# Seven block products in place of eight: the first block's gate and up projections on one Trainium2 core

## The chip, the cores and the metric

The kernel runs on one core of a Trainium2 chip. A core has a matrix engine (TensorE, PE in the profile), three engines for elementwise work (VectorE = DVE, ScalarE = ACT, GpSimd = POOL) and a queue (SyncE, SP) that starts transfers. The engines run their own instruction streams and meet at semaphores. Matmul results land in PSUM, everything else lies in SBUF. The metric is the device time of one execution in microseconds; lower is better.

## The reference

Two transformer models are computed on 512 tokens of width 1024. The first ("first block" here) has two layers, each of feed-forward, mixer and feed-forward; the second has one layer of another kind, and is not touched in what it computes. The part that matters is the feed-forward of the first block, run four times (two layers, two each), in float32:

```python
def swiglu(h, wg, wu, wd):
    return (jax.nn.silu(h @ wg) * (h @ wu)) @ wd

x = x + 0.5 * swiglu(rms_norm(x, ffn_norm_g[l, 0]), ffn_w_gate[l, 0], ffn_w_up[l, 0], ffn_w_down[l, 0])
```

Here `h` is 512 x 1024, gate `wg` and up `wu` are 1024 x 2816, down `wd` is 2816 x 1024. The 2816 hidden columns are 22 tiles of 128 (NF = 22), the 1024 inputs are 8 chunks of 128 (KD = 8).

## The kernel before

Values lie transposed: 128 channels on the partitions, 512 tokens (T) along the free axis. TensorE multiplies in a reduced float32 (fp32r), and each product is made of three: high part of the weight by high part of the data, high by low, low by high. So every 128x128 block of weight costs three matmuls of 512 columns. The high part is a rounding copy and the low part the difference to the original.

Weights pass through four slots (SLOTS = 4) of 128 x 1024 floats. For each slot SyncE loads `w_raw`, ScalarE writes `w_hi` (function `split`, line 919), GpSimd writes `w_lo` (line 874), and TensorE consumes it in 24 matmuls (`dense`, line 2163). A turn of four slots holds gate and up of hidden tile 2q, then gate and up of tile 2q+1. The hidden tiles come in three parts (PARTS) of 8, 8 and 6; behind each part stands the down projection of these tiles, 8 slots with one 128-row tile of the output each, added to `x_lat` on VectorE (line 1610).

In the feed-forward of the first block (`late_ffn`) the norm's factor per token is applied behind the product. For one hidden tile VectorE does four things: gate bank times `rstd` (line 1593), up bank times `rstd` (1597), product of the two (1600), low part of the result (1602). ScalarE does the SiLU (1002) and the high part (1005). Slot order and these few waits set the order of the work; there is no planner. The loop over the tiles is a hardware loop on each engine, and so is the one over the two layers.

Some waits that recur below: `slot_used` counts slots that TensorE is done with and lets ScalarE overwrite the high part; `hi_ready` lets GpSimd start a low part; `lo_ready` lets TensorE start a slot; `x_updated` counts finished rows of `x_lat`.

Of the kernel before, what the change touches and what calls it, by code (L numbers as in the profile page):

```python
# [63 lines left out]
SLOT_ENDS = (1, 3, LATE_ITEMS - 1)  # L64

# [122 lines left out]
def build(nc, a, out):  # L188
    ctx = ExitStack()
    with ctx:  # L190
# [18 lines left out]
        w_raw = put("w_raw", [P, SLOTS, SLOT])  # L209
        w_hi = put("w_hi", [P, SLOTS, SLOT], F32R)  # L210
# [149 lines left out]

        cond = over("cond", [P, KD, COND_M], (nc.sbuf_usable_end - 4 * KD * COND_M) // 32 * 32)
# [5 lines left out]
        ctx_rows = over("ctx_rows", [P, TCT, D], h_at)  # L367
        ctx_squares = over("ctx_squares", [P, KD, C], h_at + 4 * TCT * D)
        least = over("least", [P, P], normed_at + 4 * TC)
        end_squares = over("end_squares", [P, KD, T], h_at + 4 * KD * T)  # L370
# [49 lines left out]
        h_hi_ready = signal("h_hi_ready", (NORMS + 1) * KD)  # L420
        h_lo_ready = signal("h_lo_ready", (NORMS + 1) * KD, 2)
        scaled = signal("scaled", 4 * NF)
# [65 lines left out]
        cond_ready = sem("cond_ready")  # L488
# [6 lines left out]
        item_done_2 = sem("item_done_2")  # L495
        copied_2 = sem("copied_2")
        rotated_2 = sem("rotated_2")
        rot_read_2 = sem("rot_read_2")
        roped_2 = sem("roped_2")
# [44 lines left out]
        merge_sq = sem("merge_sq")  # L544
        merge_sum = sem("merge_sum")
        merge_std = sem("merge_std")
        merge_inv = sem("merge_inv")
        merge_normed = sem("merge_normed")
        merged = sem("merged")
        merge_hi = sem("merge_hi")  # L550
        merge_lo = sem("merge_lo")
# [16 lines left out]
        def mix_low(c):  # L568

            return mix_lo[0][:, c, :] if c < 2 else mix_lo[1][:, c - 2, :]  # L570

# [95 lines left out]
        def _(sp):  # L667
# [32 lines left out]
            def gate_and_up(turn, f, gate, up):  # L700
                for i in range(SLOTS):
                    load_slot(turn, i, slot_tile(i), (gate, up)[i % 2][:, :, bass.ds(f + i // 2 * P, P)])

            def ffn(layer, s, gate, up, down, done=0):

                for f0, nf in PARTS:
                    turn, _ = slot_of(layer, s)
                    with sp.Fori(done if f0 == 0 else 0, nf // 2) as it:
                        gate_and_up(turn + it, it * (2 * P) + f0 * P, gate, up)
# [95 lines left out]
            with sp.Fori(0, DEPTH) as layer:  # L805
                for j in range(2):
                    n = layer * 2 + j
                    ffn(layer, FFN_S0[j], ffn_gate[n], ffn_up[n], ffn_down[n])
                    if j == 0:
                        mixer(layer)  # L810
# [4 lines left out]
            sp.wait_ge(*x_updated(DEPTH - 1, FFN_Y0[1]))  # L815
# [27 lines left out]
            sp.wait_ge(roped_2, 2 * RET_H)  # L843
            sp.wait_ge(copied_2, N_2)
# [23 lines left out]
        def _(pool):  # L868
# [32 lines left out]
            per_layer, at_attention = LAYER_SLOTS // SLOTS, (OUT_S0 + SLOTS) // SLOTS  # L901
            for layer in range(DEPTH):
                with pool.Fori(0, at_attention) as it:
                    low(it + layer * per_layer)
                attention(layer)
                with pool.Fori(0, per_layer - at_attention) as it:
                    low(it + (layer * per_layer + at_attention))
            with pool.Fori(0, SLOTS_ALL // SLOTS - DEPTH * per_layer) as it:
                low(it + DEPTH * per_layer)
# [3 lines left out]
        def _(act):  # L913
# [7 lines left out]
            def square(layer, v, y, c, groups):  # L921
# [6 lines left out]
                last.then_inc(sq_ready.sem, 1)  # L928

# [62 lines left out]
            def late_ffn(layer, s, f, then):  # L992

                for part, (f0, nf) in enumerate(PARTS):
                    turn, _ = slot_of(layer, s + SLOTS)
                    with act.Fori(0, nf // 2) as it:
                        for i in range(2):
                            tile = it * 2 + (f + f0 + i)
                            split(turn + it, 2 * i)

                            act.wait_ge(*scaled(layer, it * 4 + (2 * (f + f0 + i) + 1)))
                            nc.scalar.activation(silu_1[:, i, :], silu_1[:, i, :], ACT.Silu).then_inc(silu_done.sem, 1)
                            split(turn + it, 2 * i + 1)
                            act.wait_ge(*gated_ready(layer, tile + 1))
                            nc.scalar.activation(a1_hi[:, bass.ds(it * 2 + i, 1), :], gated_1[:, i:i + 1, :],
                                                 ACT.Copy).then_inc(a_hi_ready.sem, 1)
                    s += 2 * nf
                    turn, _ = slot_of(layer, s + SLOTS)
                    if part < len(PARTS) - 1:
                        with act.Fori(0, KD // SLOTS) as it:  # L1010
                            for i in range(SLOTS):
                                split(turn + it, i)
                    else:

                        for c in range(KD):
                            split(turn + c // SLOTS, c % SLOTS)
                            if c:
# [1902 lines left out]
```

## Time and profile before

| quantity | value |
|---|---|
| three runs | 3766.74, 3767.45, 3774.50 us; median 3767.45 us |
| profiled execution | span 3773.9 us from first to last instruction; the slowest of the three runs took 3774.50 us |
| TensorE matmuls | busy 3591.6 us, 95% of the span, 18352 of them |
| TensorE weight loads | busy 2848.7 us (they overlap the matmuls) |
| VectorE | 1361.0 us, 36% |
| ScalarE | 1280.9 us, 34% |
| GpSimd | 1416.5 us, 38%; 1273.5 us of it are 516 low parts |
| DMA | 29% of 16 engines' time, 85 GB/s |
| mean granted TensorE clock | 0.973 of full speed |

How it is read. "Busy" is the union of the times in which an engine had an instruction running. A matmul's listed duration includes its way through the pipeline, so two consecutive ones overlap; what one costs in a dense stream is the distance between two starts. On the other engines a duration also holds the time in which an instruction, already started, is kept from its data. The views are: the page's summary; stretches ("windows") with the busy time of each engine; timelines, which list instructions by start time; groups of instructions by line, operation and shape; and the list of who waited for whom.

### The profile page before, as it was taken

What the parts mean: (1) busy time and instruction counts of PE and PEld (TensorE: products, weight loads), DVE (VectorE), ACT (ScalarE), POOL (GpSimd) and SP (SyncE); (2) the same over time, 40 slices, a digit from 0 to 9 for tenths busy, and PEclk for the clock granted to TensorE, in tenths of its full rate; (3) what the DMA queues carried; (4) which work ended last, traced back from release to release, by engine and by line L of the source; (5) the groups of instructions that cost most, each with busy time, mean ns of one, the idle gap of its engine ahead of it and who ended that gap; (6) DMA issues with size and microseconds to landing.
All of it is one profiled execution on the core that took longest, in us unless ns stands there. A gap on an engine that the chain in (4) does not pass through costs nothing. (4 is left out here: it accounts for less than half of the span.)

```text
span 3773.9 us, 50732 instructions
## 1 busy us (share of the span) xinstructions
PE 3591.6 (95%) x18352; PEld 2848.7 (75%) x18352; DVE 1361.0 (36%) x1928; ACT 1280.9 (34%) x2014; POOL 1416.5 (38%) x756
## 2 busy tenths in 40 slices
PE   7999999999999999999999998999998997879998
PEld 6888776688887888666688886888886874648886
DVE  4233645542325223645542336111115104561112
ACT  4222435542224223435542224212123234243223
POOL 4444333344444444333344442223232430024443
PEclk8999999999999999999999999999998998889999
DMA  4332443233323333333233332222212321013331
GB/s 133 96 99 84 99 119 113 85 90 98 97 84 101 96 99 89 100 113 107 85 95 100 95 99 63 64 64 61 66 52 61 89 77 52 1 45 93 96 95 61
DMA packets 569026, 322.34 MB, mean 85 GB/s; under 512 B 30266, under 2 KB 563360, under 8 KB 568480
## 3 DMA queue, kind: packets, MB, share of 16 engines
q1 hardware_dynamic: 568864, 320.22, 29.1%
q8 instruction: 97, 1.59, 0.2%
q14 instruction: 65, 0.53, 0.0%
HBM read 318.08 MB, written 2.10 MB: 85 GB/s over the span
## 5 line engine op out<-in xcount | busy, mean ns | idle before, releaser
L874 POOL TENSOR_TENSOR w_lo<-w_raw,w_hi 128x1024 fp32r<-128x1024 f32 x516 | 1273.5, 2468 | 2109.4 <-ACT w_hi L919 2109.4
L919 ACT ACTIVATE w_hi<-w_raw 128x1024 fp32r<-128x1024 f32 x516 | 546.8, 1060 | 1800.7 <-PE psum L2163 1685.8
L2163 PE MATMUL psum<-xg_hi,w_hi 128*128 128x512 f32 x1456 | 572.7, 393 | 12.2 <-DVE xg_lo L1485 10.4
L2163 PE MATMUL psum<-xg_hi,w_lo 128*128 128x512 f32 x1456 | 568.2, 390 | 0.0
L2163 PE MATMUL psum<-xg_lo,w_hi 128*128 128x512 f32 x1408 | 549.5, 390 | 0.0
L2163 PE MATMUL psum<-h_hi,w_hi 128*128 128x512 f32 x1248 | 504.3, 404 | 30.7 <-DVE h_ctx_lo L1534 21.6
L2163 PE MATMUL psum<-h_lo,w_hi 128*128 128x512 f32 x1248 | 491.1, 394 | 0.0
L2163 PE MATMUL psum<-h_hi,w_lo 128*128 128x512 f32 x1248 | 491.1, 393 | 0.0
L2163 PE MATMUL psum<-a_hi,w_hi 128*128 128x512 f32 x1232 | 433.0, 375 | 4.9 <-DVE a_lo L1602 4.2
L2163 PE MATMUL psum<-a_lo,w_hi 128*128 128x512 f32 x1232 | 432.7, 374 | 0.0
L2163 PE MATMUL psum<-a_hi,w_lo 128*128 128x512 f32 x1232 | 432.3, 374 | 0.0
L2163 PEld LDWEIGHTS psum<-xg_hi,w_hi 128*128 128x128 f32 x1456 | 274.5, 189 | 75.3 <-DVE xg_lo L1485 14.3
L2163 PEld LDWEIGHTS psum<-xg_hi,w_lo 128*128 128x128 f32 x1456 | 274.3, 188 | 57.5
L2163 PEld LDWEIGHTS psum<-h_hi,w_hi 128*128 128x128 f32 x1248 | 236.2, 189 | 103.9 <-issue 35.1
L2163 PEld LDWEIGHTS psum<-xg_lo,w_hi 128*128 128x128 f32 x1408 | 265.5, 189 | 55.9 <-issue 1.2
L2163 PEld LDWEIGHTS psum<-h_lo,w_hi 128*128 128x128 f32 x1248 | 236.9, 190 | 53.4 <-issue 4.8
L2163 PEld LDWEIGHTS psum<-h_hi,w_lo 128*128 128x128 f32 x1248 | 236.7, 190 | 50.9
L2163 PEld LDWEIGHTS psum<-a_hi,w_hi 128*128 128x128 f32 x1232 | 218.8, 188 | 49.4 <-DVE a_lo L1602 5.9
L2163 PEld LDWEIGHTS psum<-a_hi,w_lo 128*128 128x128 f32 x1232 | 219.2, 188 | 42.1
L2163 PEld LDWEIGHTS psum<-a_lo,w_hi 128*128 128x128 f32 x1232 | 219.1, 188 | 41.1
L1561 DVE TENSOR_TENSOR gated<-silu_g,psum 128x512 f32<-128x512 f32 x66 | 37.6, 597 | 487.1 <-ACT silu_g L972 487.1
L1597 DVE TENSOR_TENSOR gated<-psum,rstd 128x512 f32<-128x512 f32 x88 | 60.9, 692 | 420.6 <-PE psum L2163 420.6
(454 smaller groups left out, 4399.7 us busy)
## 6 DMA issues: line engine op xcount, KB each, us to landing
w_raw<-ffn_w SPq DMA_DIRECT2D x120, 512.0 KB, 3.8
w_raw<-ffn_w_gate SPq DMA_DIRECT2D x88, 512.0 KB, 3.8
w_raw<-ffn_w_up SPq DMA_DIRECT2D x88, 512.0 KB, 3.8
ada_raw<-ada_w SPq DMA_DIRECT2D x72, 512.0 KB, 4.5
w_raw<-ffn_w_down SPq DMA_DIRECT2D x64, 512.0 KB, 4.1
w_raw<-w_in SPq DMA_DIRECT2D x60, 512.0 KB, 3.8
w_raw<-ffn_w_down SPq DMA_DIRECT2D x32, 384.0 KB, 3.4
w_raw<-w_out SPq DMA_DIRECT2D x24, 512.0 KB, 4.0
```

The costliest lines, as they stand in the source:

```text
L874: nc.gpsimd.tensor_tensor(w_lo[:, i, :], w_raw[:, i, :], w_hi[:, i, :].bitcast(F32), ALU.subtract).then_inc(lo_ready, 1)
L919: nc.scalar.activation(w_hi[:, pos, :], w_raw[:, pos, :], ACT.Copy).then_inc(hi_ready, 1)
L1561: last = nc.vector.tensor_tensor(gated[:, i, o:o + n], silu_g[:, i, o:o + n], up, ALU.mult)
L1597: nc.vector.tensor_tensor(gated_1[:, i, :], psum[:, 3 * i + 1, :], rstd[:, 0:T], ALU.mult).then_inc(scaled.sem, 1)
L2163: last = nc.tensor.matmul(dst, w[:, pos, k * P:(k + 1) * P], rhs[g][r](k0 + k), start=k == 0 and m == 0, stop=k == nk - 1 and m == 2)
```

## The change

Gate and up of the first block's four feed-forwards are now computed for two hidden tiles at a time as a 2 x 2 block product: two tiles of rows (hidden), two halves of the inputs (4 chunks each, HALF_K = 4), two halves of the tokens (256 each, HALF_T). Seven products of half size stand in place of eight. They need sums of weight blocks, sums of data blocks and sums of the results.

- A unit is the gate (or the up) of two hidden tiles. Its weights are a set of seven blocks of 128 x 512 (`set_hi`, `set_lo`): four of the original and three sums. TensorE does 7 x 4 x 3 = 84 matmuls of 256 columns (`product`) where it did 2 x 24 = 48 of 512 columns. Two sets take turns: gate units use set 0, up units set 1.
- For each unit VectorE makes four sums of raw weights (`set_sums_of`, `set_last_sum`) and the low part of the last block (`set_last_low`); ScalarE makes three high parts of 1024 columns and one of 512; GpSimd makes three low parts of 1024 columns (`set_low`), the third behind VectorE's low part.
- VectorE puts the seven products together in `joined`: the first copied from PSUM, the rest added or multiplied, nine instructions a unit.
- The data blocks `b1`, `b2`, `t1` to `t4` with their high and low parts are made for every chunk once a feed-forward (`b_high`, `b_low`) in place of `xg_high`, `xg_low`.
- The down projection keeps its matmuls and reads its weights from the set's memory.
- The loop over the layers is written out on ScalarE, VectorE and TensorE, and so are the loops over pairs on ScalarE and VectorE. Some semaphores are merged, some buffers moved.

VectorE, one hidden tile of the feed-forward before (lines 1593 to 1602, then the next tile):

```order
L1593 TENSOR_TENSOR silu_87<-psum,rstd 128x512
L1597 TENSOR_TENSOR gated_88<-psum,rstd 128x512
L1600 TENSOR_TENSOR gated_88<-gated_88,silu_87 128x512
L1602 TENSOR_TENSOR a_lo<-gated_88,a_hi 128x512
L1593 TENSOR_TENSOR silu_87<-psum,rstd 128x512
```

VectorE, one up unit of the changed kernel and the three sums before it, in the middle of a part (`gated_173` is `gated_1`, `silu_172` is `silu_1`, `set_lo_178` the low parts of set 0):

```order
L1668 SCALAR_TENSOR_TENSOR set_sums<-w_raw 128x512
L1669 TENSOR_TENSOR w_raw<-w_raw 128x512
L1671 SCALAR_TENSOR_TENSOR set_sums<-set_sums,w_raw 128x512
L1803 COPY gated_173<-psum 128x256
L1806 TENSOR_TENSOR gated_173<-psum,gated_173 128x256
L1808 TENSOR_TENSOR gated_173<-psum,gated_173 128x256
L1678 TENSOR_TENSOR w_raw<-w_raw,set_sums 128x512
L1812 TENSOR_TENSOR gated_173<-psum,gated_173 128x256
L1853 TENSOR_TENSOR silu_172<-silu_172,rstd 128x1024
L1815 TENSOR_TENSOR gated_173<-psum,silu_172 128x256
L1682 TENSOR_TENSOR set_lo_178<-w_raw,set_hi_176 128x512
L1818 TENSOR_TENSOR gated_173<-psum,gated_173 128x256
```

The unit goes on with L1820 (from PSUM, 256), L1822 (256) and L1824 (512), both with SBUF operands alone. In place of four instructions a tile there are fifteen a unit, and in gate units the low part L1794 (1024 columns) of the pair before stands where L1853 stands here.

GpSimd, one turn of four slots before:

```order
L874 TENSOR_TENSOR w_lo<-w_raw,w_hi 128x1024
L873 REGISTER_ALU
L874 TENSOR_TENSOR w_lo<-w_raw,w_hi 128x1024
L873 REGISTER_ALU
L874 TENSOR_TENSOR w_lo<-w_raw,w_hi 128x1024
```

GpSimd, the same place of the changed kernel, the gate's set (178) and the start of the up's (179):

```order
L928 TENSOR_TENSOR set_lo_178<-w_raw,set_hi_176 128x1024
L929 REGISTER_ALU
L930 TENSOR_TENSOR set_lo_178<-set_sums,set_hi_176 128x1024
L932 REGISTER_ALU
L934 ISA
L935 TENSOR_TENSOR set_lo_178<-w_raw,set_hi_176 128x1024
L927 REGISTER_ALU
L928 TENSOR_TENSOR set_lo_179<-w_raw,set_hi_177 128x1024
```

A turn had four low parts and now has six, and the third of each set waits (L934) for an instruction of VectorE.

The diff, cut to its core:

```diff
+            def set_low(turn, g, r):
+                hi, lo = set_hi[r], set_lo[r]
+                pool.wait_ge(*set_hi_ready(*g(3, 1)))
+                nc.gpsimd.tensor_tensor(lo[:, 0:SLOT], w_raw[:, 2 * r, :], hi[:, 0:SLOT].bitcast(F32), ALU.subtract).then_inc(set_lo_ready.sem, 1)
+                pool.wait_ge(*set_hi_ready(*g(3, 2)))
+                nc.gpsimd.tensor_tensor(lo[:, SLOT:2 * SLOT].rearrange("p (a n) -> p a n", a=2), set_sums, ...).then_inc(set_lo_ready.sem, 1)
+                pool.wait_ge(*set_hi_ready(*g(3, 3)))
+                pool.wait_ge(*last_lo_ready(*g(1, 1)))
+                nc.gpsimd.tensor_tensor(lo[:, 2 * SLOT:3 * SLOT], w_raw[:, 2 * r + 1, :], hi[:, 2 * SLOT:3 * SLOT].bitcast(F32), ALU.subtract).then_inc(lo_ready, 2)
...
+            def set_high(turn, g, r, free=(2, 2, 2), steps=range(3)):
+                hi = set_hi[r]
+                for step in steps:
+                    act.wait_ge(slot_used, turn * SLOTS + (2 * r + free[step]))
+                    if step == 0:
+                        act.wait_ge(slot_loaded[2 * r], turn * 16 + 16)
+                        nc.scalar.activation(hi[:, 0:SLOT], w_raw[:, 2 * r, :], ACT.Copy).then_inc(set_hi_ready.sem, 1)
+                    elif step == 1:
+                        act.wait_ge(*set_sum(*g(4, 3)))
...
+                        up = gate_unit(layer, j, 2 * q, 1, 0)
+                        set_high(turn, up, 1)
...
+                        set_last_high(up, 1)
...
+                            set_high(turn, gate, 0)
...
+                        act.wait_ge(*scaled(layer, j * (NF // 2) + q + 1))
+                        nc.scalar.activation(silu_1[:], silu_1[:], ACT.Silu).then_inc(silu_done.sem, 2)
...
+            def set_sums_of(turn, g, r):
+                first, second = w_raw[:, 2 * r, :], w_raw[:, 2 * r + 1, :]
...
+                dve.wait_ge(*set_lo_ready(*g(2, 0)))
+                nc.vector.scalar_tensor_tensor(set_sums[:, 0, :], second[:, 0:half], -1.0, second[:, half:SLOT], ALU.mult, ALU.subtract).then_inc(set_sum.sem, 1)
+                nc.vector.tensor_tensor(second[:, 0:half], first[:, 0:half], second[:, 0:half], ALU.subtract).then_inc(set_sum.sem, 1)
...
+                nc.vector.scalar_tensor_tensor(set_sums[:, 1, :], set_sums[:, 0, :], -1.0, first[:, 0:half], ALU.mult, ALU.subtract).then_inc(set_sum.sem, 1)
+            def set_last_sum(g, r):
+                last = w_raw[:, 2 * r, SLOT // 2:SLOT]
+                dve.wait_ge(*set_lo_ready(*g(2, 1)))
...
+                nc.vector.tensor_tensor(last, last, set_sums[:, 1, :], ALU.subtract).then_inc(set_sum.sem, 1)
...
+                        joined(turn, gate, 0, silu_1, (root, root), during_gate, (scaled.sem, 1))
+                        if q < pairs[-1]:
+                            set_sums_of(turn + 1, next_gate, 0)
...
+                        joined(turn, up, 1, gated_1, (silu_1[:, 0, :], silu_1[:, 1, :]), during_up, (gated_ready.sem, 2))
...
+                def unit(turn, r, g, first=False):
...
+                    pe.wait_ge(*combined(*g(7, -7)))
+                    pe.wait_ge(*set_lo_ready(*g(2, 1)))
+                    product(r, 0, whole[:, every], b1_hi, b1_lo, every, before=blocks(1, 2)).then_inc(product_done.sem, 1)
+                    pe.wait_ge(*set_lo_ready(*g(2, 2)))
+                    product(r, 2, w_part[:, every], t1_hi, t1_lo, every, before=blocks(2, 2))
+                    product(r, 3, w_part[:, HALF_T:T], t2_hi, t2_lo, every, onto=True, ...).then_inc(product_done.sem, 1)
...
+                    pe.wait_ge(lo_ready, turn * SLOTS + (SLOTS + 2 * r + 2))
+                    product(r, 4, z_part[:, every], t3_hi, t3_lo, every, ...).then_inc(product_done.sem, 1)
+                    pe.wait_ge(*combined(*g(7, 1)))
+                    product(r, 1, whole[:, every], b2_hi, b2_lo, every, onto=True).then_inc(product_done.sem, 1)
+                    pe.wait_ge(*combined(*g(7, 3)))
+                    product(r, 6, w_part[:, every], b2_hi, b2_lo, slice(HALF_T, T), onto=True).then_inc(product_done.sem, 1)
+                    pe.wait_ge(*combined(*g(7, 4)))
+                    product(r, 5, z_part[:, every], t4_hi, t4_lo, every, onto=True, ...).then_inc(slot_used, 2)
...
-            with pe.Fori(0, DEPTH) as layer:
+            for layer in range(DEPTH):
```

`joined` counts in `combined`: 1 is the copy L1803, 3 is L1808, 4 is L1812 (behind the last weight sum L1678), 7 is L1820.

## Rows read from the trace of the kernel before

**Rows 1.** The page, busy time of each engine.
```profile
PE 3591.6 (95%) x18352; PEld 2848.7 (75%) x18352; DVE 1361.0 (36%) x1928; ACT 1280.9 (34%) x2014; POOL 1416.5 (38%) x756
```
**Rows 2.** Stretches: length, busy us (instructions) by engine, granted clock, DMA.
```profile
300.00:387.00 87.00, 85.96 (x380) 70.83 (x379) 36.30 (x36) 29.48 (x37) 42.49 (x18) 1.00 0.31 90
387.00:430.00 43.00, 38.50 (x144) 27.37 (x143) 30.13 (x31) 19.80 (x29) 13.35 (x6) 0.92 0.43 90
3110.00:3140.00 30.00, 21.04 (x56) 9.82 (x55) 16.41 (x18) 17.07 (x26) 0.00 (x0) 0.87 0.31 80
```
**Rows 3.** Timeline of TensorE, 512 columns: first and last of 20.
```profile
299.65 0.39 PE L2163 MATMUL psum<-xg_hi,w_lo 128*128 128x512 f32 x1
...
303.95 0.39 PE L2163 MATMUL psum<-xg_hi,w_hi 128*128 128x512 f32 x1
```
**Rows 4.** Timeline of VectorE, one hidden tile and the next one's start.
```profile
302.79 0.69 DVE L1593 TENSOR_TENSOR silu<-psum,rstd 128x512 f32<-128x512 f32 x1 [4.75 <-PE psum L2163]
...
309.15 0.69 DVE L1600 TENSOR_TENSOR gated<-gated,silu 128x512 f32<-128x512 f32 x1
310.77 1.87 DVE L1602 TENSOR_TENSOR a_lo<-gated,a_hi 128x512 f32 x1 [0.94 <-ACT a_hi L1005]
313.67 0.69 DVE L1593 TENSOR_TENSOR silu<-psum,rstd 128x512 f32<-128x512 f32 x1 [1.03 <-PE psum L2163]
```
**Rows 5.** Timeline of TensorE, 256 columns alone: first and last of 21.
```profile
3012.76 0.28 PE L2625 MATMUL psum<-w_hi,h_ctx_hi 128*128 128x256 f32 x1
...
3015.16 0.28 PE L2625 MATMUL psum<-w_hi,h_ctx_lo 128*128 128x256 f32 x1
```
**Rows 6.** Timeline of GpSimd, the low parts beside rows 4.
```profile
303.93 2.39 POOL L874 TENSOR_TENSOR w_lo<-w_raw,w_hi 128x1024 fp32r<-128x1024 f32 x1 [3.05 <-ACT w_hi L919]
309.37 2.73 POOL L874 TENSOR_TENSOR w_lo<-w_raw,w_hi 128x1024 fp32r<-128x1024 f32 x1 [3.04 <-ACT w_hi L919]
```
**Rows 7.** Timelines of VectorE and of GpSimd in the mixer.
```profile
504.04 0.69 DVE L1627 TENSOR_TENSOR rope_in<-rope_in,rope 128x512 f32<-128x512 f32 x1 [3.70 <-PE psum L2274]
504.65 0.68 DVE L1628 TENSOR_TENSOR normed<-psum,rope 128x512 f32<-128x512 f32 x1
505.37 2.18 DVE L1633 TENSOR_TENSOR q_diff<-rope_in,normed 128x512 f32<-128x512 f32 x1
...
504.31 2.68 POOL L874 TENSOR_TENSOR w_lo<-w_raw,w_hi 128x1024 fp32r<-128x1024 f32 x1 [5.85 <-ACT w_hi L919]
```
**Rows 8.** Timelines at the program's start, where both engines have work waiting.
```profile
28.14 2.85 DVE L1485 SCALAR_TENSOR_TENSOR xg_lo<-x_lat,next_gains,xg_hi 128x512 fp32r<-128x512 f32 x1
27.63 2.82 POOL L874 TENSOR_TENSOR w_lo<-w_raw,w_hi 128x1024 fp32r<-128x1024 f32 x1
...
30.92 2.84 DVE L1485 SCALAR_TENSOR_TENSOR xg_lo<-x_lat,next_gains,xg_hi 128x512 fp32r<-128x512 f32 x1
30.41 2.81 POOL L874 TENSOR_TENSOR w_lo<-w_raw,w_hi 128x1024 fp32r<-128x1024 f32 x1
```
**Rows 9.** Groups by line and shape: busy us, mean ns, idle before.
```profile
L919 ACT ACTIVATE w_hi<-w_raw 128x1024 fp32r<-128x1024 f32 x516 | 546.8, 1060 | 1800.7 <-PE psum L2163 1685.8 <-PE psum L2625 51.6 <-PE psum L2405 29.3
L1602 DVE TENSOR_TENSOR a_lo<-gated,a_hi 128x512 f32 x88 | 164.7, 1871 | 82.5 <-ACT a_hi L1005 82.5
L1561 DVE TENSOR_TENSOR gated<-silu_g,psum 128x256 f32<-128x256 f32 x22 | 9.1, 414 | 0.0
L2065 DVE TENSOR_TENSOR factors<-factors,gq 128x1024 f32<-128x1024 f32 x8 | 9.8, 1224 | 20.5 <-ACT factors L1409 20.5
```
**Rows 10.** Timeline of VectorE, last part of a feed-forward's down projection.
```profile
396.57 0.68 DVE L1479 TENSOR_TENSOR rstd<-rstd,squares 128x512 f32<-128x512 f32 x1
397.17 0.68 DVE L1610 SCALAR_TENSOR_TENSOR x_lat<-psum,x_lat 128x512 f32<-128x512 f32 x1
398.34 2.39 DVE L1485 SCALAR_TENSOR_TENSOR mix_lo<-x_lat,layer_gains,xg_hi 128x512 fp32r<-128x512 f32 x1 [0.50 <-ACT xg_hi L933]
```
**Rows 11.** Waits of TensorE: us in total, times, longest.
```profile
PE psum L2148 <- DVE rstd L1479: 15.0, 4, 5.5
PE psum L2163 <- DVE xg_lo L1485: 10.4, 5, 7.5
```

More of the change, by code:

```diff
@@ L570, in mix_low, with gate_unit @@
             return mix_lo[0][:, c, :] if c < 2 else mix_lo[1][:, c - 2, :]
+        def gate_unit(layer, j, f0, r, it):
+            first = j * NF + f0 + r
+            return lambda each, n: (layer, it * (2 * each) + (first * each + n))
         LAT = [(0, 0, T)]
@@ new lines, in down_low, with late_ffn @@
+            def down_low(turn):
+                for i in range(SLOTS):
+                    at = slice(i % 2 * SLOT, (i % 2 + 1) * SLOT)
+                    pool.wait_ge(hi_ready, turn * SLOTS + (i + 1))
+                    nc.gpsimd.tensor_tensor(set_lo[i // 2][:, at], w_raw[:, i, :], set_hi[i // 2][:, at].bitcast(F32), ALU.subtract).then_inc(lo_ready, 1)
+            def late_ffn(layer, j, s):
+                for f0, nf in PARTS:
+                    turn, _ = slot_of(layer, s)
+                    with pool.Fori(0, nf // 2) as it:
+                        for r in range(2):
+                            set_low(turn + it, gate_unit(layer, j, f0, r, it), r)
+                    s += 2 * nf
+                    turn, _ = slot_of(layer, s)
+                    with pool.Fori(0, KD // SLOTS) as it:
+                        down_low(turn + it)
+                    s += KD
@@ L990, in ffn @@
                     s += KD
-            def late_ffn(layer, s, f, then):
-                for part, (f0, nf) in enumerate(PARTS):
[L995 to L1017, printed above, removed]
-                                then(c - 1)
-                    s += KD
@@ L1138, in mixer_projections @@
                 act.wait_ge(*cmp_kv_done(layer, 1))
+                act.wait_ge(*lam_step(layer, 3))
                 for g in range(NSA_G):
@@ L2205, in ffn, with product @@
                     y += KD
-            def late_ffn(layer, v, s, f, y):
-                def gate_and_up(turn, tile, i, first=False):
-                    pe.wait_ge(*gated_ready(layer, tile - 1))
-                    for u in range(2):
-                        pe.wait_ge(lo_ready, turn * SLOTS + (SLOTS + 2 * i + u + 1))
-                        dense(2 * i + u, 0, KD, [xg], [psum[:, 3 * i + u, :]], rows_ready(layer, v + 1 if v else 0) if first and u == 0 else None).then_inc(slot_used, 1)
-                        if first and u == 0:
-                            norm_sums(layer, v, [(0, T)], 5)
+            def product(r, block, dst, hi, lo, cols, onto=False, before=None):
+                for k in range(HALF_K):
+                    if before is not None:
+                        before(k)
+                    at = slice(block * (SLOT // 2) + k * P, block * (SLOT // 2) + (k + 1) * P)
+                    for m, (w, x) in enumerate(((set_hi, hi), (set_hi, lo), (set_lo, hi))):
+                        last = nc.tensor.matmul(dst, w[r][:, at], x[:, k, cols], start=not onto and k == 0 and m == 0, stop=k == HALF_K - 1 and m == 2,
+                                                skip_group_check=True)
+                return last
@@ L2236, in late_ffn @@
                             pe.wait_ge(*x_updated(layer, it * SLOTS + (y + i - 1)))
-                            dense(i, 0, nf, [halves(a1_hi, a1_lo)], [psum[:, 6 + i % 2, :]], activations if i == 0 else None).then_inc(slot_used, 1)
+                            for k in range(nf):
+                                if i == 0:
+                                    activations(k)
+                                at = slice(i % 2 * SLOT + k * P, i % 2 * SLOT + (k + 1) * P)
+                                for m, (w, x) in enumerate(((set_hi, a1_hi), (set_hi, a1_lo), (set_lo, a1_hi))):
+                                    last = nc.tensor.matmul(psum[:, 6 + i % 2, :], w[i // 2][:, at], x[:, k, :], start=k == m == 0, stop=k == nf - 1 and m == 2)
+                            last.then_inc(slot_used, 1)
                     s += KD
```

491 lines of the change are left out of this document (355 added, 136 removed).

## The prediction

> **What bounds the kernel now.** I read the page first: TensorE is busy 95% of the span [rows 1], the other three engines a third each. Next the stretch 300 to 387 us, gate and up of one part of eight hidden tiles: 85.96 of 87.00 us busy, clock 1.00 [rows 2]. So this stage is bound by the matmul stream. The timeline gives its step: 20 matmuls of 512 columns start between 299.65 and 303.95, 4.30 / 19 = 0.226 us each [rows 3]. VectorE's first instruction of a tile comes at 302.79 and again at 313.67: one hidden tile of gate and up, 48 matmuls, takes 10.88 us [rows 4]. There are 4 feed-forwards x 22 tiles = 88 such steps, 957 us of the 3774. The changed kernel has 88 units of 84 matmuls, so I compare 10.88 us with the time of a unit.
>
> **TensorE's share.** In the other model is a stream of 256-column matmuls, each with its own weight load: 21 starts between 3012.76 and 3015.16, 2.40 / 20 = 0.120 us [rows 5]. A unit is 84 x 0.120 = 10.1 us, 0.8 us less than before; over 88 units that is -69 us. That is the whole gain: the eighth of the columns that goes is 12.5%, but the fixed part of a matmul's step (0.226 x 2 = 0.453 for 1024 columns against 4 x 0.120 = 0.480) gives five points back. Weight loads nearly double and hide behind the matmuls, as rows 5 show.
>
> [...]
>
> **VectorE and GpSimd.** Here are the two other engines in one unit. GpSimd: three low parts. One takes 2.39 us when nothing disturbs it and 2.73 when VectorE is at work [rows 6]; 3 x 2.4 = 7.2 us. VectorE: six instructions of 512 columns on SBUF operands alone (three sums, last sum, last low part, last product of `joined`) at 0.69 [rows 4], one of 1024 at 1.22 and eight of 256 at 0.41 [rows 9]: 4.1 + 1.2 + 3.3 = 8.7 us. Each fits into 10.1 us. Together they fit only if they don't disturb each other, and they do. At 504 us VectorE has three instructions around one low part of GpSimd (504.31 to 506.99) [rows 7]. The first, two SBUF inputs, was there before it and lengthens the low part by 0.3 us. The second reads PSUM and runs beside it in its normal 0.68. The third has two SBUF inputs again, is started at 505.37 and ends at 507.55, 0.56 us after the low part: it has stood until the low part was over. In the feed-forward itself the same: L1602 starts at 310.77, the low part ends at 312.10, L1602 at 312.64, and its mean is 1871 ns over 88 against 690 for its neighbour of equal shape [rows 4, 6, 9]. Where both have work queued they take turns, one instruction each: low parts start at 27.63 and 30.41, and one VectorE instruction gets done between two of them, a period of 2.78 us [rows 8]. So the two are exclusive for whole instructions, as soon as VectorE has two SBUF inputs.
>
> The Trainium skill (SBUF — State Buffer, SBUF: two separate sides) says the same as a rule: VectorE and GpSimd share one pair of ports under an exclusive lock, which whoever starts first has for its whole instruction, with two SBUF inputs on VectorE against a reading GpSimd. It speaks against this change, and by it a unit would be the walk below and not the 10.1 us of TensorE; the trace agrees, by the 0.56 us of rows 7.
>
> Before, this cost nothing: VectorE had 36.3 of 87 us of work [rows 2]. Now I walk one unit in the middle of a part, from the end of its three sums (0), with GpSimd's times from rows 6 to 8 and ScalarE's 1.06 a high part [rows 9]:
> - 0 to 1.3: three PSUM instructions. ScalarE has the sums' high part at 1.1, GpSimd's second low part runs 1.1 to 3.5.
> - Last sum: stands until 3.5, done 4.05. PSUM add to 4.45; 1024 columns to 5.6 (its input, high part or SiLU, is there by 4.4); PSUM to 6.0; last low part to 6.65.
> - That releases the third low part, 6.65 to 9.0. VectorE does two from PSUM to 7.5, stands until 9.0, does the 256 product to 9.3.
> - The next set's first low part is due since 6.9 and takes its turn: 9.3 to 11.65. The last product stands, done 12.2. Three sums: 14.1.
>
> Sum: 8.7 of own work less 0.4 of overlap between independent neighbours, plus 5.8 us of standing: 14.1 us a unit. TensorE follows: it may start its fourth product only behind `combined` 1 (0.4), the sixth behind `combined` 4 (4.45), ends at 5.9, does the next unit's first three products until 11.6 and waits some 3 us. So the bound moves from TensorE to VectorE. The bounds of this figure: nothing overlaps, 8.7 + 3 x 2.35 = 15.7; perfect packing of the ports only, GpSimd 3 x 2.3 plus VectorE's SBUF instructions less their fixed part (0.55 for 512, 1.1 for 1024, 0.28 for 256), 3.3 + 1.1 + 0.3 = 4.7, together 11.6. I take the walk, since rows 8 show the turn-taking it uses.
>
> **Edges of a part.** The first unit of a part starts with its sums done, but the row of `x_lat`, the last low part, the next unit's three sums and two low parts of GpSimd (1.4 + 1.9 + 2 x 2.3, with waits between) stand before its copy: `combined` 1 at about 8.3 us instead of 5.8. The second unit's comes 13.1 later, each further one 14.1, and the last unit ends 4.3 after its copy (three products). Part of 8: 8.3 + 13.1 + 6 x 14.1 + 4.3 = 110.3 against 87.0, +23.3. Part of 6: 8.3 + 13.1 + 4 x 14.1 + 4.3 = 82.1 against 65.3, +16.8. A feed-forward: 2 x 23.3 + 16.8 = +63; four of them: +254. The low part of the last pair is done about 4 us after the last unit, inside the 4.1 us that the down projection takes to reach it: nothing, or 1 us a part.
>
> **The other edits.** Data blocks: in place of one low part, VectorE has four to seven instructions a chunk. In the last down projection of layer 0 a chunk has 6 x 3 x 0.227 = 4.1 us, in which already stand the row, a norm sum and a low part stretched to 2.39 [rows 10]; with 6 x 0.41 + 0.69 in its place it is 4.5 us of work and one turn of GpSimd, 2.3, so some 2.5 us too much for each of four chunks: +10 once. At the start the same, 20 us of block building against 5.3 us of low parts before: +10, since TensorE waits there already [rows 11] and part of it hides. Behind the mixer a chunk has 5.4 us and few low parts; the entry chain there is longer by about 5 us, but the stalls it has before (15.0 us in four [rows 11]) move behind later products: 0, between -10 and +15. SiLU on 1024 in one instruction, high parts on ScalarE (3.5 in place of 2 a unit, 3.7 us of 14): hidden; without the cover ScalarE would need 5 us a unit. Written-out loops: 0, since code between loops runs in dense stretches already; -2 to +5. Loads: same bytes, nothing.
>
> **Sum.** 3774 + 254 + 20 = 4048 on the profiled execution. Its 3774 is the slowest of the runs; the median lies 7 lower: **4041 us**.
>
> **Rivals.**
> 1. *The ports pack better.* VectorE keeps the ports through its back-to-back instructions and the low parts fall beside PSUM work. Then the walk has one turn less (12.65), down to the port sum of 11.6. At 12.65: parts 6.5 + 7 x 12.65 + 4.3 = 99 and 74, +33 a feed-forward, +134; with the 20: 3921. At 11.6: +54, 3841. For it: in rows 10 VectorE strings three instructions together undisturbed. Against it: there GpSimd had nothing due; rows 8.
> 2. *The clock falls.* TensorE waits about 4 us in each unit. In the stretch 387 to 430 it is busy 38.5 of 43 us and the granted clock is 0.92, at 3110 to 3140 21 of 30 and 0.87 [rows 2]. A unit with half its matmuls at the lower level (1.2 GHz) has 15 us of TensorE instead of 10.1, and the chain fourth to sixth product, 4.3 us, becomes up to 8.6 and holds VectorE: 15.5 a unit, +35 and +26 a part, +384: 4171. Against it: 10.1 of 14.1 us is dense, and single waits stay near 3 us.
> 3. *Faster.* The low parts fall into VectorE's idle time, as in rows 2 where 18 instructions of GpSimd leave TensorE untouched, and TensorE's 10.1 us decide. The place is the last sum and the last product of a unit; it decides as soon as VectorE stands less than 10.1 - 8.3 = 1.8 us a unit in place of 5.8. Then -69 + 20: 3718. Against it: 4.7 + 6.9 us of port use don't go into 10.1.
>
> **Chances.** Forecast 0.60, rival 1 0.20, rival 2 0.12, rival 3 0.08. No change would need rival 1's floor plus luck at the edges, 0.02; a difference under 0.2% (8 us) can't be told from none. Faster 0.08, slower 0.90. The range takes in most of rival 1 and rival 2: 3870 to 4175.
>
> **What would show it.** Of the changed kernel: weight-sum, last-product and low-part groups of VectorE with means far above 690 ns (1.5 to 2.5 us), while its 256-column PSUM groups stay near 410; TensorE's waits headed by VectorE's copy L1803 and add L1812, some 3 us at a time; 256-column steps of 0.120; VectorE over 85% busy in the gate and up stretches; two units about 28 us apart instead of 21.8. I am wrong if these groups stay near 690 ns, if GpSimd's low parts are waited for instead, or if a unit's period is under 11 us.

## The result, and the profile of the changed kernel

The changed kernel takes 4030.8 us (median of 4 runs, 4020.2 to 4033.4), the kernel before 3767.1 us beside it (4 runs, 3766.7 to 3774.5): ratio 1.068, 95% interval 1.066 to 1.070. The profiled execution has a span of 4031.0 us against 3773.9, so the two traces differ by 257.1 us. The mean granted clock is 0.946 against 0.973.

The first line of the page, to be held against [rows 1]:

```profile
PE 3643.8 (90%) x21520; PEld 3035.2 (75%) x21520; DVE 2183.1 (54%) x3037; ACT 1371.3 (34%) x2131; POOL 1669.4 (41%) x844
```

VectorE's busy time rises by 822 us and GpSimd's by 253. A stretch of two units in the middle of a part, with the columns of [rows 2]:

```profile
376.00:404.00 28.00, 23.77 (x175) 23.36 (x175) 25.01 (x31) 9.07 (x10) 16.40 (x7) 0.88 0.28 75
```

VectorE, busy 36 of 87 us there before, is busy 25.0 of 28 (89%), its standing included. What TensorE waits for, in us, times and longest, over the whole span:

```profile
PE psum L2499 <- DVE silu L1803: 100.6, 42, 3.5
PE psum L2499 <- DVE gated L1803: 64.9, 36, 3.5
...
PE psum L2434 <- DVE rstd L1626: 18.7, 8, 5.5
PE psum L2499 <- DVE b_lo L1641: 14.6, 4, 12.6
PE psum L2499 <- DVE t_lo L1653: 13.8, 7, 6.0
```

The first two are one place, the copy of the first product out of PSUM, behind which the bank is free for the fourth: 78 waits of up to 3.5 us. One whole unit on VectorE, from copy to copy, and GpSimd's low parts beside it (start, duration, engine, line, out and inputs, idle time before):

```profile
382.54 0.41 DVE L1803 COPY silu<-psum 128x256 f32<-128x256 f32 x1
...
383.86 0.68 DVE L1678 TENSOR_TENSOR w_raw<-w_raw,set_sums 128x512 f32<-128x512 f32 x1
384.46 0.42 DVE L1812 TENSOR_TENSOR silu<-psum,silu 128x256 f32<-128x256 f32 x1
385.77 2.11 DVE L1794 TENSOR_TENSOR a_lo<-gated,a_hi 128x1024 fp32r<-128x1024 f32 x1 [0.89 <-ACT a_hi L1095]
...
390.10 0.43 DVE L1820 TENSOR_TENSOR silu<-psum,silu 128x256 f32<-128x256 f32 x1 [0.96 <-PE psum L2499]
390.44 1.19 DVE L1822 TENSOR_TENSOR silu<-silu,rstd 128x256 f32<-128x256 f32 x1
391.56 2.89 DVE L1824 TENSOR_TENSOR silu<-silu,rstd 128x512 f32<-128x512 f32 x1
394.37 0.68 DVE L1668 SCALAR_TENSOR_TENSOR set_sums<-w_raw 128x512 f32<-128x512 f32 x1
...
396.17 0.41 DVE L1803 COPY gated<-psum 128x256 f32<-128x256 f32 x1
...
383.85 2.95 POOL L930 TENSOR_TENSOR set_lo<-set_sums,set_hi 128x1024 fp32r<-128x1024 f32 x1 [3.58 <-ACT set_hi L1011]
388.95 2.40 POOL L935 TENSOR_TENSOR set_lo<-w_raw,set_hi 128x1024 fp32r<-128x1024 f32 x1 [2.16 <-DVE set_lo L1682]
391.31 2.59 POOL L928 TENSOR_TENSOR set_lo<-w_raw,set_hi 128x1024 fp32r<-128x1024 f32 x1
```

Copy to copy is 13.63 us; the neighbouring ones are 13.75 and 13.76. Three of VectorE's instructions with two SBUF inputs end just behind a low part: L1822 at 391.63 (the low part at 391.35), L1824 at 394.45 (393.90), L1794 at 387.88 (386.80). None of the three takes a value from GpSimd, so they do not wait for its results. The PSUM instruction L1820 starts in the middle of a low part and keeps its 0.43. The groups of VectorE over the whole span (mean ns is the last number before the second bar):

```profile
L1824 DVE TENSOR_TENSOR silu<-silu,rstd 128x512 f32<-128x512 f32 x44 | 118.0, 2681 | 0.0
L1669 DVE TENSOR_TENSOR w_raw<-w_raw 128x512 f32<-128x512 f32 x88 | 103.7, 1178 | 0.0
L1824 DVE TENSOR_TENSOR gated<-gated,silu 128x512 f32<-128x512 f32 x44 | 100.2, 2277 | 0.0
L1853 DVE TENSOR_TENSOR silu<-silu,rstd 128x1024 f32<-128x1024 f32 x44 | 84.7, 1926 | 32.1 <-ACT silu L1116 32.1
L1822 DVE TENSOR_TENSOR silu<-silu,rstd 128x256 f32<-128x256 f32 x44 | 84.4, 1917 | 0.0
L1671 DVE SCALAR_TENSOR_TENSOR set_sums<-set_sums,w_raw 128x512 f32<-128x512 f32 x88 | 83.7, 951 | 0.0
L1678 DVE TENSOR_TENSOR w_raw<-w_raw,set_sums 128x512 f32<-128x512 f32 x88 | 83.4, 948 | 2.8 <-POOL set_lo L928 2.7
L1794 DVE TENSOR_TENSOR a_lo<-gated,a_hi 128x1024 fp32r<-128x1024 f32 x44 | 80.4, 1828 | 42.5 <-ACT a_hi L1095 42.5
L1822 DVE TENSOR_TENSOR gated<-gated,silu 128x256 f32<-128x256 f32 x44 | 74.7, 1697 | 0.0
L1682 DVE TENSOR_TENSOR set_lo<-w_raw,set_hi 128x512 fp32r<-128x512 f32 x88 | 70.1, 797 | 2.3 <-ACT set_hi L1019 1.9
L1668 DVE SCALAR_TENSOR_TENSOR set_sums<-w_raw 128x512 f32<-128x512 f32 x88 | 68.7, 781 | 0.1
```

Taken over their undisturbed 0.41, 0.69 and 1.22 us, and per unit (L1822, L1824 and the pair L1853, L1794 stand once in each, as two groups of 44), that is 1.79 + 1.40 + 0.66 + 0.49 + 0.26 + 0.26 + 0.11 + 0.09 = 5.1 us of standing in a unit, averaged over all 88.

**Where the 257 us are.** The updates of `x_lat` (L1610 before, L1867 after) mark the parts; from the last update of one part to the first of the next lies gate and up of one part, with the ends of both neighbours. Start of the program to the first update: 128.7 before, 162.4 after. Sorted:

| | before, us | after, us | difference |
|---|---|---|---|
| part of 8 tiles, 8 times | 92.5 | 110.6 | +18.1 each, +145 |
| part of 6 tiles, 4 times | 70.7 | 83.2 to 84.4 | +13.1 each, +52 |
| program's start, less its part | | | +15.6 |
| last down projection of layer 0 | 29.1 | 40.7 | +11.6 |
| entries of the other three feed-forwards | | | +9.9, +5.9, +7.8 |
| second model (behind the last update) | 1490.9 | 1500.5 | +9.6 |

The last down projection of all is 0.5 us shorter. Of the eight parts of 8 tiles four lie between two updates and are measured alone; the first part of each feed-forward is put at the same +18.1, and what it has beyond that is counted with its start or entry. So the units cost +197, everything else +60.

### The profile page after: what moved, and what is told of

Same layout as the page of the kernel before. It is cut to its first block and busy times, and to the rows that moved or that the text cites. A ratio compares the mean times of both kernels' runs of the same rounds, so it can differ in the third digit from the quotient of the medians.

```text
span 4031.0 us, 56145 instructions
## 1 busy us (share of the span) xinstructions
PE 3643.8 (90%) x21520; PEld 3035.2 (75%) x21520; DVE 2183.1 (54%) x3037; ACT 1371.3 (34%) x2131; POOL 1669.4 (41%) x844
## 5 line engine op out<-in xcount | busy, mean ns | idle before, releaser
L897 POOL TENSOR_TENSOR w_lo<-w_raw,w_hi 128x1024 fp32r<-128x1024 f32 x244 | 595.1, 2441 | 1305.6 <-ACT w_hi L976 1305.5
L976 ACT ACTIVATE w_hi<-w_raw 128x1024 fp32r<-128x1024 f32 x244 | 258.1, 1059 | 880.6 <-PE psum L2448 774.5
L2499 PE MATMUL psum<-b_hi,set_hi 128*128 128x256 f32 x1056 | 344.9, 327 | 188.4 <-DVE silu L1803 100.6
L2499 PE MATMUL psum<-t_hi,set_hi 128*128 128x256 f32 x1408 | 410.8, 292 | 25.3 <-DVE t_lo L1653 13.8
L2499 PE MATMUL psum<-t_lo,set_hi 128*128 128x256 f32 x1408 | 405.1, 288 | 0.0
L2499 PE MATMUL psum<-t_hi,set_lo 128*128 128x256 f32 x1408 | 403.8, 287 | 0.0
L930 POOL TENSOR_TENSOR set_lo<-set_sums,set_hi 128x1024 fp32r<-128x1024 f32 x88 | 251.7, 2860 | 283.9 <-ACT set_hi L1011 283.9
L2499 PE MATMUL psum<-b_lo,set_hi 128*128 128x256 f32 x1056 | 334.0, 316 | 0.0
L2499 PE MATMUL psum<-b_hi,set_lo 128*128 128x256 f32 x1056 | 333.9, 316 | 0.0
L942 POOL TENSOR_TENSOR set_lo<-w_raw,set_hi 128x1024 fp32r<-128x1024 f32 x96 | 239.4, 2507 | 166.0 <-ACT set_hi L1024 165.6
L2499 PEld LDWEIGHTS psum<-t_hi,set_hi 128*128 128x128 f32 x1408 | 279.3, 198 | 33.4 <-DVE t_lo L1653 15.6
L935 POOL TENSOR_TENSOR set_lo<-w_raw,set_hi 128x1024 fp32r<-128x1024 f32 x88 | 214.7, 2440 | 216.3 <-DVE set_lo L1682 199.9
L928 POOL TENSOR_TENSOR set_lo<-w_raw,set_hi 128x1024 fp32r<-128x1024 f32 x88 | 228.2, 2593 | 145.4 <-ACT set_hi L1008 145.1
```

The costliest lines, as they stand in the source:

```text
L897: nc.gpsimd.tensor_tensor(w_lo[:, i, :], w_raw[:, i, :], w_hi[:, i, :].bitcast(F32), ALU.subtract).then_inc(lo_ready, 1)
L928: nc.gpsimd.tensor_tensor(lo[:, 0:SLOT], w_raw[:, 2 * r, :], hi[:, 0:SLOT].bitcast(F32), ALU.subtract).then_inc(set_lo_ready.sem, 1)
L930: nc.gpsimd.tensor_tensor(lo[:, SLOT:2 * SLOT].rearrange("p (a n) -> p a n", a=2), set_sums, hi[:, SLOT:2 * SLOT].bitcast(F32).rearrange(" ...
L935: nc.gpsimd.tensor_tensor(lo[:, 2 * SLOT:3 * SLOT], w_raw[:, 2 * r + 1, :], hi[:, 2 * SLOT:3 * SLOT].bitcast(F32), ALU.subtract).then_inc( ...
L942: nc.gpsimd.tensor_tensor(set_lo[i // 2][:, at], w_raw[:, i, :], set_hi[i // 2][:, at].bitcast(F32), ALU.subtract).then_inc(lo_ready, 1)
L976: nc.scalar.activation(w_hi[:, pos, :], w_raw[:, pos, :], ACT.Copy).then_inc(hi_ready, 1)
```

## The experiments

In all of them the changed kernel is the base, but for the two of the kernel before. What they are to tell apart: theory 1 says that the low parts cost time because GpSimd and VectorE exclude each other; theory 2 says that GpSimd's help is worth what it takes off VectorE, and that the added work alone is what costs.

**All low parts on VectorE.** GpSimd's three instructions of a set go to VectorE (two lines of the edit stand for all):

```diff
-                nc.gpsimd.tensor_tensor(lo[:, 0:SLOT], w_raw[:, 2 * r, :], hi[:, 0:SLOT].bitcast(F32), ALU.subtract)...
             def set_last_sum(g, r):
+                low_of(0, g, r)      # the same subtraction, nc.vector.tensor_tensor
...
             def set_last_low(turn, g, r):
+                low_of(1, g, r)
+                low_of(2, g, r)
```

> The changed kernel, but VectorE itself makes the three low parts of a weight set (1024 columns each, two SBUF inputs) and GpSimd none in the gate and up units; the result is the same. Theory 1 (VectorE and GpSimd shut each other out for whole instructions): VectorE's own work grows from 8.3 by 3 x 1.17 to 11.8 us a unit, but nothing stands, so a unit takes 11.8 instead of the 13.7 us measured in the changed kernel, about 3890 us in all. Theory 2 (VectorE simply has too much to do or its order is bad, GpSimd is innocent): a unit grows by 3.5 us to 17.2, about 4300 us.

Measured: 3881.3 us (4 runs; ratio to the kernel before 1.0279, 1.0262 to 1.0296). VectorE does 264 instructions more, and the kernel is 150 us faster than the changed one. Copy to copy is 11.25 to 11.39 us in the middle of a part, 0.5 less than theory 1 had put. In one such unit the low part takes VectorE 1.22 us, and nothing is stretched:

```profile
348.93 1.22 DVE L1673 TENSOR_TENSOR set_lo<-w_raw,set_hi 128x1024 fp32r<-128x1024 f32 x1
350.18 0.69 DVE L1683 TENSOR_TENSOR w_raw<-w_raw,set_sums 128x512 f32<-128x512 f32 x1
...
356.13 0.41 DVE L1829 TENSOR_TENSOR silu<-silu,rstd 128x256 f32<-128x256 f32 x1
356.46 0.68 DVE L1831 TENSOR_TENSOR silu<-silu,rstd 128x512 f32<-128x512 f32 x1
```

Theory 2 falls: a low part on GpSimd costs VectorE more than doing it.

**One and two low parts on GpSimd.** The same edit for the first low part only (two are left on GpSimd), or for the first two (one is left).

> The changed kernel, but VectorE makes the first of a set's three low parts, GpSimd the other two; the result is the same. Theory 1 (exclusion): own work 9.5 us, one low part less to stand for, some 12.3 us a unit, about 3925 us. Theory 2 (VectorE overloaded, GpSimd innocent): 13.7 + 1.2 = 14.9 us a unit, about 4120 us.

> The changed kernel, with GpSimd making only the third low part of a set (the w block of slot 2r+1) and VectorE the first two. Theory 1 (VectorE and GpSimd take the ports for whole instructions): a low part costs VectorE 1.2 us of its own, or a stand of up to 2.4 where GpSimd makes it, less what falls beside VectorE's instructions from PSUM. With three on GpSimd the unit was 13.7 us, with two 12.75, with none 11.3, so with one 11.3 to 12.1, 3880 to 3930 us in all. If the third low part falls wholly beside the PSUM instructions that stand behind it in VectorE's order, the unit drops below 11.3 and the kernel below 3880. Theory 2 (VectorE's work alone sets the unit, GpSimd is no hindrance): each low part taken from VectorE saves 1.2 us, the unit is 10.1 to 10.3 and the kernel near 3780.

Measured: 3951.1 us with two (ratio 1.0465, 1.0447 to 1.0482), 3910.7 with one (1.0346, 1.0326 to 1.0365). With two the unit is 0.4 us longer than theory 1 had put, with one it lies in its range; theory 2 is some 2 us off in both. With what stands above and below, copy to copy in the middle of a part:

| low parts on GpSimd | on VectorE | unit, us | kernel to before |
|---|---|---|---|
| 3 | 0 | 13.7 | 1.068 |
| 2 | 1 | 12.7 to 12.8 | 1.047 |
| 1 | 2 | 11.9 to 12.1 | 1.035 |
| 0 | 3 | 11.3 to 11.4 | 1.028 |
| 0 | 0 (left out) | 10.1 | 0.991 |

Each low part moved to GpSimd makes the unit 0.7 to 1.0 us longer, though it takes 1.2 us off VectorE: by this difference VectorE stands about 2 us for it. The third one does not hide beside the PSUM instructions behind it.

**No low parts, GpSimd short and long.** Both leave out the low parts of the sets: GpSimd computes 8 columns of each and fills the rest with zeros, in one piece (0.95 us) or in 16 pieces (1.44 us by the trace). What they compute is therefore not the result of the model.

```diff
-                nc.gpsimd.tensor_tensor(lo[:, 0:SLOT], w_raw[:, 2 * r, :], hi[:, 0:SLOT].bitcast(F32), ALU.subtract)...
+                nc.gpsimd.tensor_tensor(lo[:, 0:8], w_raw[:, 2 * r, 0:8], hi[:, 0:8].bitcast(F32), ALU.subtract)
+                for at in range(0, SLOT, piece):     # piece: 1024, or 64
+                    nc.gpsimd.memset(lo[:, max(at, 8):at + piece].bitcast(F32), 0.0)
```

> The changed kernel with the low parts of the gate and up sets left out: GpSimd subtracts 8 columns only and fills the rest with zeros in one instruction that reads nothing (0.95 us in place of 2.4). Waits and order stay. Theory 1 (exclusion): VectorE runs its 8.3 us undisturbed, TensorE's 84 x 0.120 = 10.1 us decide, about 3770 us (the gain of TensorE and the longer edges cancel). Theory 2 (VectorE's own order): unchanged, about 4030 us.

> As the run with the short fill (low parts left out, zeros instead), but the zeros are written in 16 pieces, so that GpSimd is busy for about as long as with its low parts (2.4 us each) and still reads nothing but 8 columns. Theory 1 (exclusion by reading instructions): within 15 us of the short fill, about 3780 us. Rival (the length of GpSimd's instructions counts through the waits for its semaphores, not through the ports): near the changed kernel, 4000 us and more.

Measured: 3744.1 us (ratio 0.9912, 0.9894 to 0.9929) and 3745.0 (0.9906, 0.9887 to 0.9925), 26 and 35 us under what theory 1 had put. The stretch 308 to 346 us of the one with 16 pieces, in the columns of the stretch above:

```profile
308.00:346.00 38.00, 38.00 (x319) 38.00 (x318) 29.52 (x57) 17.66 (x20) 17.61 (x187) 1.00 0.32 90
```

TensorE never waits and copy to copy is 10.07 to 10.09 us, that is 84 x 0.120. VectorE's sums and products beside such a fill:

```profile
325.89 0.69 DVE L1831 TENSOR_TENSOR silu<-silu,rstd 128x512 f32<-128x512 f32 x1
326.49 0.69 DVE L1675 SCALAR_TENSOR_TENSOR set_sums<-w_raw 128x512 f32<-128x512 f32 x1
327.10 0.68 DVE L1676 TENSOR_TENSOR w_raw<-w_raw 128x512 f32<-128x512 f32 x1
...
326.57 1.44 POOL L930 MEMSET set_lo<- 128x56 f32 x16
```

The fills last from 326.57 to 328.01, through the second and the third of them, and none is longer than 0.69 us. So GpSimd's being at work does not by itself stop VectorE; with its reading of 1024 columns left out, half as much time again at filling costs nothing. It is not a test of the full 2.4 us, since the pieces came out shorter than expected. That the length of GpSimd's work is not what counts there rests on the stretched L1822 and L1824 above, which take nothing from it. These kernels also give the ceiling of the idea: with the low parts free, 0.9% is all that can be won, because the rest of the change costs 36 us outside the units (-68 in the units, -32 in all; below).

**Low parts in halves.** Each of GpSimd's instructions of 1024 columns as two of 512.

> The changed kernel with each low part of a set made in two GpSimd instructions of 512 columns; the result is the same. Theory 1 (whole instructions exclude each other, turn by turn): GpSimd's share of the ports is the same or a little more, but a VectorE instruction stands 1.2 us at most and GpSimd, which has time to spare, comes later: 12.7 to 13.7 us a unit, 3960 to 4030 us. If both packed by time and not by turns, or if GpSimd's fixed part were large, it would be slower: 4040 us and more.

Measured: 4012.6 us (1.0624, 1.0609 to 1.0640), 0.5% under the changed kernel, inside the expected range and near its upper end. The unit is 13.7 to 13.8 us, as before. VectorE and the halves in the middle of a part:

```profile
357.13 1.77 DVE L1832 TENSOR_TENSOR silu<-silu,rstd 128x512 f32<-128x512 f32 x1
358.84 1.78 DVE L1676 SCALAR_TENSOR_TENSOR set_sums<-w_raw 128x512 f32<-128x512 f32 x1
360.54 1.77 DVE L1677 TENSOR_TENSOR w_raw<-w_raw 128x512 f32<-128x512 f32 x1
362.24 0.68 DVE L1679 SCALAR_TENSOR_TENSOR set_sums<-set_sums,w_raw 128x512 f32<-128x512 f32 x1
...
355.63 2.74 POOL L943 TENSOR_TENSOR set_lo<-w_raw,set_hi 128x512 fp32r<-128x512 f32 x2 [0.63 <-DVE set_lo L1690]
358.32 3.44 POOL L931 TENSOR_TENSOR set_lo<-w_raw,set_hi 128x512 fp32r<-128x512 f32 x2
```

The turns became shorter and more: 1.7 us instead of the 2.78 of [rows 8], and VectorE stands at four places of a unit (three of them above) for some 1.1 us instead of once or twice for 2.2. So cutting GpSimd's reading into shorter instructions leaves the unit as long as it was. The 29 us between the two profiled executions (4002.0 against 4031.0) are not all the edit's: 9.4 lie in the second model, whose length differs between two executions of one and the same kernel (next experiment). In nine of the twelve parts the last unit is shorter, 9.7 us instead of 11.8; behind the first part of a feed-forward the second unit is longer, 13.3 instead of 12.2.

**The kernel before with TensorE's layer loop written out**, as the change does it, and nothing else; then the same kernel once more.

```diff
-            with pe.Fori(0, DEPTH) as layer:
+            for layer in range(DEPTH):
```

> The kernel before, with nothing changed but TensorE's loop over the two layers of the first model written out. The second model's feed-forward with 512 and 256 columns in turn takes 9.6 us more in the changed kernel although its code is the same: six matmuls start 1.060 instead of 1.041 us apart. Theory A (where TensorE's loop body lies in the program decides): the step becomes 1.06 here too and the time 3775 to 3778 us. Theory B (where the buffers lie, or what the other engines do): 1.041 and 3767 us.

> The kernel before with only TensorE's layer loop written out, once more, for the second model's period. Belongs to the build: 1.060 us again. Belongs to the execution: 1.040 possible.

Measured: 3786.0 us (12 runs, 3772.7 to 3792.5; ratio 1.0020, 1.0007 to 1.0033); the second time 3775.6, one run. The profiled executions are 3790.7 and 3773.8 us, and differ in the second model. Its stretch 2600 to 2640 us, TensorE's busy time and instructions first, in the kernel before, in this one, and in this one again:

```profile
2600.00:2640.00 40.00, 40.00 (x233) 35.28 (x232) 4.91 (x7) 9.16 (x12) 10.46 (x6) 1.00 0.22 66
```

```profile
2600.00:2640.00 40.00, 40.00 (x229) 34.67 (x228) 3.96 (x6) 8.52 (x11) 11.96 (x5) 1.00 0.18 54
```

```profile
2600.00:2640.00 40.00, 40.00 (x233) 34.99 (x232) 4.97 (x8) 9.71 (x14) 11.96 (x5) 1.00 0.22 64
```

At the same granted clock of 1.00 and with no waits, six matmuls take 1.040 us in the first and third and 1.060 in the second. The same kernel shows both, so this belongs to an execution, not to the code. In both executions, though, the first model is 6 us longer than in the one trace of the kernel before, 3 in each of the two mixers. That this comes with the loop written out is likely but not shown: the second mixer's stretch also differs by 3.9 us between the two kernels without low parts, which differ in GpSimd's fills alone.

**The changed kernel again, and with one more instruction** (a one-column fill on VectorE at the start).

> The changed kernel once more, to read the six-matmul period of the second model. If the period belongs to the build, it is 1.060 us again; if it belongs to the execution, it can be 1.040.

> The changed kernel with one more instruction, a 1-column fill on VectorE at the start (it changes no engine's work elsewhere). The second model's six-matmul period was 1.060 us in three kernels and 1.040 in five with the same TensorE code there. If the period goes with where the programs lie or how they are phased, this may turn it to 1.040 (then 9 us less in all, about 4022); if it goes with the work before, it stays at 1.060.

Measured: 4029.8 and 4030.0 us, one run each, both with 1.060. The last update comes at 2527.3 and 2532.7 us (2530.5 in the first profile), so the first model lies within 5.4 us in the three. One more instruction turned nothing. What sets the period of an execution stays open: eight of the ten kernels have a single profile, and 1.060 came in six of the twelve profiles, in all three of the changed kernel and its copy with one more instruction.

## Why the prediction was right, and where it was not, point by point

Forecast 4041 us, range 3870 to 4175; measured 4030.8. The sign, the cause and the size of the whole held, but two terms missed and offset each other: the units cost 197 us instead of 254, the rest 60 instead of 20. That the whole came within 0.3% is luck; the units alone were 29% over.

- **TensorE's step.** Predicted 0.120 us for 256 columns, 84 of them 10.1 us. The kernels without low parts show exactly 10.07 to 10.09. Their parts are 6.3 us (of 8) and 4.5 (of 6) shorter than before, 8 x 6.3 + 4 x 4.5 = 68 us in all, against a predicted gain of 69.
- **The exclusion.** The Trainium skill (SBUF — State Buffer, SBUF: two separate sides) has VectorE with two SBUF inputs and a reading GpSimd lock each other out for whole instructions; the runs agree on both conditions: L1824 ends 0.55 us after the low part it stood for, PSUM instructions pass at 0.43, and a GpSimd that only writes disturbs nothing (0.69). The Trainium skill, in the same section, gives the ports to whoever starts first; here that holds for a lead of 0.07 us or more, and not for one of 0.01 (next point).
- **The walk of a unit.** Predicted 14.1 us, measured 13.7. The order missed at one place. The walk let GpSimd's second low part (L930) go ahead of the last sum (L1678), which would stand until 3.5. In the trace the low part is started at 383.85 and the sum at 383.86, the sum runs its normal 0.68, and the low part is lengthened to 2.95. It is so in 74 of the 88 sets, where L930 is listed 0.006 to 0.015 us ahead. In the 11 in which it is 0.07 to 0.37 us ahead, the sum stands for it as walked, 2.58 to 2.85 us. One of them:

```profile
344.40 2.82 DVE L1678 TENSOR_TENSOR w_raw<-w_raw,set_sums 128x512 f32<-128x512 f32 x1
344.28 2.40 POOL L930 TENSOR_TENSOR set_lo<-set_sums,set_hi 128x1024 fp32r<-128x1024 f32 x1 [2.38 <-ACT set_hi L1011]
```

  So the walk missed by 0.2 us the time at which the high part is ready (1.3 instead of 1.1), and with it which engine goes first. The stand moves to the next instruction of VectorE with two SBUF inputs, L1794 or L1853, and is shorter there, because a PSUM add and 0.9 us of idle time pass beside the low part. L1822 and L1824 stand as walked. The 0.4 us is a balance: in the 46 units of 13.5 to 13.9 us VectorE stands 4.8 instead of 5.8 and its instructions overlap by 0.8 instead of 0.4, but it is idle for 1.0 that the walk put at nothing (8.64 + 4.83 - 0.81 + 1.05 = 13.7). The shorter stand is a part of rival 1.
- **The wait at L1812.** Predicted as the second place where TensorE waits some 3 us. It heads no wait: with the last sum early, the fourth add is done at 384.9 instead of behind the low part. The waits at L1803 are there, 78 of them.
- **Edges of a part.** This is the term that was mis-sized: +23.3 and +16.8 predicted, +18.1 and +13.1 measured. Of the 5.2 us that a part of 8 is under the forecast, five periods at 0.4 less make 2.0, and the second copy came 12.2 us after the first instead of 13.1. The largest piece is the last period: 11.8 us instead of 14.1, because no sums and no first low part of a next set stand in front of the last unit's copy (409.93 to 421.76 in the part of 6).
- **The other edits.** The last down projection of layer 0 was +11.6 (predicted +10); without low parts it is +8.1. The start was +15.6 (+10): the kernel without low parts has its first update at 132.7, so of the 15.6 some 10.3 come without low parts on GpSimd too, with VectorE's block building, and 5.3 are put down to the ports. The entries were given 0 and cost 9.9, 5.9 and 7.8. Those behind the mixers cost 11.1 and 6.3 without low parts as well, so they are not the ports. 3 us of each may be the written-out loop of TensorE (predicted 0, -2 to +5; +6 in all in the experiment, not shown to be the loop's). The remaining 3 to 8 are put down to VectorE's longer chain to the first blocks, which no run tests apart: its waits (L1626, L1641 and L1653, 47 us in all against the 25 of [rows 11]) did not move behind later products as the prediction held. The entry between the layers, +5.9, is +1.1 without low parts, so there it is the ports.
- **Second model.** +9.6 us in the profile, nothing predicted. The kernel before with one loop written out showed 1501.7 and 1484.5 us there in two executions, so a difference of this size isn't to be put down to the change.
- **Rival 2, the clock.** It does fall: at 385 us TensorE's steps are 0.213 us instead of 0.120, and the mean granted clock of the stretch is 0.88. Timeline of TensorE where the granted clock goes back from 1.2 to 2.4 GHz in the middle of a product; the starts are 0.21 us apart above, 0.12 below:

```profile
388.08 0.41 PE L2499 MATMUL psum<-b_hi,set_lo 128*128 128x256 f32 x1
388.30 0.41 PE L2499 MATMUL psum<-t_hi,set_hi 128*128 128x256 f32 x1
388.51 0.36 PE L2499 MATMUL psum<-t_lo,set_hi 128*128 128x256 f32 x1
388.71 0.28 PE L2499 MATMUL psum<-t_hi,set_lo 128*128 128x256 f32 x1
388.83 0.28 PE L2499 MATMUL psum<-t_hi,set_hi 128*128 128x256 f32 x1
```

  But the unit with the low stretch is no longer than another gate unit that has the full clock. Both, with TensorE's busy time first and the granted clock behind the engines:

```profile
1487.38:1501.02 13.64, 10.33 (x84) 10.13 (x84) 12.61 (x17) 4.54 (x5) 7.89 (x3) 1.00 0.29 79
382.54:396.17 13.63, 12.81 (x84) 12.61 (x84) 11.64 (x16) 4.53 (x5) 7.90 (x3) 0.77 0.31 82
```

  In the second VectorE does wait 0.96 us for a product (L1820); it would else have stood those for the low part behind which L1822 ends. So rival 2 has its cause and, in the middle of a part, no price: TensorE has 3.6 us a unit to lose first.
- **Rival 3** was wrong by its own condition: VectorE stands 5.1 us, not under 1.8. With the low parts left out its number nearly comes out: 3718 predicted, 3744 measured. Of the 26 us, 16 are the other edits (36 instead of 20), 1 the gain of TensorE, and 9 the kernel before, which ran at 3776.4 us beside these kernels and not at 3767.

## What to carry to other kernels

Before work is moved to VectorE and GpSimd to relieve TensorE, list for each of their instructions whether it reads two operands from SBUF, and add the reading times of both engines as if they were one. Here VectorE's instructions with a PSUM operand and GpSimd's fills were free of it; VectorE's instructions with a single SBUF operand were not tested. Work that GpSimd does in 2.4 us and VectorE in 1.2 belongs on VectorE once both are loaded; splitting it into smaller pieces gained 0.5% at most. In such a sum, walk the first and the last unit by themselves: here, behind the first part of a feed-forward, the second period was 1.5 and the last 1.9 us shorter than those in the middle. The walk had put 1.0 and 0, and that made 3.2 of the 5.2 us by which it missed a part of 8.

## What was unexpected of the hardware

- When GpSimd's low part was listed as started up to 0.015 us ahead of VectorE's sum, VectorE went first all the same, 74 times of 74: its 0.68 us were not stretched and the low part took 2.93 to 2.97 instead of 2.40. With a lead of 0.07 us or more, 11 times of 11, VectorE stood.
- Two executions of one kernel, both at a granted clock of 1.00 with TensorE never waiting, ran the same alternating 512 and 256 column matmuls at 1.060 and at 1.040 us per six. The stream of 256 columns alone kept 0.120 in every trace.
- GpSimd's fill of 1016 columns took 0.95 us, and fills of 56 and 64 columns started 0.09 us apart (16 in 1.44); neither touched VectorE's instructions with two SBUF inputs.
